# Last weighted sums of a mixture-of-experts layer in three pairs of PSUM banks, and the roots of all norms with scale and epsilon on ScalarE

## The diff under test

The last combine goes into three pairs of banks, one for each row tile, so that TensorE no longer waits for an addition between two tiles; VectorE adds all three tiles before it turns to the norms. In all nine norm chains ScalarE's root takes the raw sum with a scale of 1/1024 and a bias of epsilon, and the multiply-add on VectorE is gone.

```diff
+        LAST = (CB, GB, DB)
...
-            for i in range(3):
-                combine(blocks, i)
+            pe.wait_ge(S("osb_ready"), blocks + 1)
+            pe.wait_ge(S("pt_ready"), blocks + 1)
+            pe.wait_ge(S("added"), 6 * blocks + 2)
+            pe.sem_inc(S("combine_go"), 1)
+            for i, (t0, n) in enumerate(TILES):
+                for hf in range(2):
+                    s64 = slice(SLOT * hf, SLOT * hf + SLOT)
+                    mm = pe.matmul(psum[0:n, LAST[i] + hf, :], pt[s64, t0:t0 + n], osb[s64, :], start=True, stop=True)
+                mm.then_inc(S("combined"), 1)
...
+            def deviation(i, n, k):
+
+                act.wait_ge(S("ss"), 3 * k + i + 1)
+                nc.scalar.activation(st[0:n, 6 + i:7 + i], st[0:n, i:i + 1], ACT.Sqrt, bias=st[0:n, 13:14], scale=1.0 / D).then_inc(S("rms"), 1)
...
-                act.wait_ge(S("ms"), i + 1)
-                nc.scalar.activation(st[0:n, 6 + i:7 + i], st[0:n, 3 + i:4 + i], ACT.Sqrt).then_inc(S("rms"), 1)
+                if i == 0:
+                    act.wait_ge(S("eps_set"), 1)
+                deviation(i, n, 0)
...
-                dve.wait_ge(S("ss"), 3 * k + i + 1)
-                v.tensor_scalar(st[0:n, 3 + i:4 + i], st[0:n, i:i + 1], 1.0 / D, EPS, ALU.mult, ALU.add).then_inc(S("ms"), 1)
                 dve.wait_ge(S("rms"), 3 * k + i + 1)
...
+            v.memset(st[:, 13:14], EPS).then_inc(S("eps_set"), 1)
             scaled(0)
...
             def last_adds(i):
-                add(blocks, i)
+                n = TILES[i][1]
+                dve.wait_ge(S("combined"), 3 * blocks + (i + 1))
+                for hf in range(2):
+                    x = acc[0:n, i, hf * 512:(hf + 1) * 512]
+                    v.tensor_tensor(x, x, psum[0:n, LAST[i] + hf, :], ALU.add).then_inc(S("added"), 1)
                 dve.wait_ge(S("added"), 6 * blocks + (2 * i + 4))
                 dve.sem_inc(S("acc_ready"), 1)
 
-            last_adds(0)
-            last_adds(1)
+            for i in range(3):
+                last_adds(i)
             for i, (t0, n) in enumerate(TILES):
-                if i == 1:
-                    last_adds(2)
                 inv = inverse_rms(i, n, 2)
```

More of the change, by code:

```diff
@@ L1088, in root @@
                 nc.scalar.activation(rest[0:n, i, :], acc[0:n, i, :], ACT.Square, accum_out=st[0:n, i:i + 1]).then_inc(S("ss"), 1)
-                act.wait_ge(S("ms"), 4 + i)
-                nc.scalar.activation(st[0:n, 6 + i:7 + i], st[0:n, 3 + i:4 + i], ACT.Sqrt).then_inc(S("rms"), 1)
+                deviation(i, n, 1)
             root(0)
@@ L1123, in _ @@
                 nc.scalar.activation(square2[0:n, i, :], acc[0:n, i, :], ACT.Square, accum_out=st[0:n, i:i + 1]).then_inc(S("ss"), 1)
-                act.wait_ge(S("ms"), 7 + i)
-                nc.scalar.activation(st[0:n, 6 + i:7 + i], st[0:n, 3 + i:4 + i], ACT.Sqrt).then_inc(S("rms"), 1)
+                deviation(i, n, 2)
             act.wait_ge(S("states_stored"), 160)
```

## What the kernel has to compute

```python
def rmsnorm(x, w):
    xf = x.astype(jnp.float32)
    xf = xf * lax.rsqrt(jnp.mean(xf * xf, axis=-1, keepdims=True) + EPS)
    return (xf * w.astype(jnp.float32)).astype(x.dtype)

def encoder_step(x, states, params):
    ...
    mix, (hr, hi, C, n, m) = mixer(rmsnorm(x, norm_mix[l]), ...)
    x = x + mix
    ff = moe(rmsnorm(x, norm_moe[l]).reshape(bsz * L, D_MODEL), w_router[l], ...)
    x = x + ff.reshape(bsz, L, D_MODEL)
    y = rmsnorm(x, norm_final)
```

## Where the time went without the edit

| what | value |
|---|---|
| time, median of 3 runs | 1308.88 us (1308.01 to 1310.18) |
| the profiled execution, its own time | 1307.82 us |
| the profiled execution, its span | 1306.1 us |
| TensorE matmuls busy | 1247.9 us, 96% |
| VectorE busy | 467.4 us, 36% |
| ScalarE busy | 168.2 us, 13% |
| GpSimd busy | 255.1 us, 20% |
| chain that ended last, by engine | PE 71%, SPq 10%, DVE 9%, DMA 4%, ACT 3%, issue 2% |
| moved by the DMA queues | 440.89 MB, mean 338 GB/s; 422 GB/s in most slices of the loop |

### Its profile

One profiled execution on the slowest core, in us unless ns is written; L12 is line 12 of the kernel. 1 busy time (PEld: TensorE's weight loads), 2 busy tenths in 40 slices (PEclk: granted clock), 3 DMA queues, 4 the chain that ended last, 5 costly groups with the idle time before them and its releaser, 6 DMA issues.

```text
span 1306.1 us, 22600 instructions
## 1 busy us (share of the span) xinstructions
PE 1247.9 (96%) x7932; PEld 566.5 (43%) x7933; DVE 467.4 (36%) x931; ACT 168.2 (13%) x299; POOL 255.1 (20%) x444
## 2 busy tenths in 40 slices
PE   7999999999599999999999999999999999999995
PEld 4666666667443333343333334333333343333332
DVE  5758757231732222232222223222222232222224
ACT  3651015102300000000000000000000000000002
POOL 1067760000421111112111111111111112111100
PEclk9999999999699999999999999999999999999998
DMA  8323331497379999999999999999999999999994
GB/s 223 97 65 97 97 97 65 132 319 302 146 295 417 421 421 423 422 422 422 422 422 422 422 422 422 422 422 422 422 422 422 422 422 423 422 422 422 423 422 182
DMA packets 97120, 440.89 MB, mean 338 GB/s; under 512 B 16100, under 2 KB 45312, under 8 KB 47936
## 3 DMA queue, kind: packets, MB, share of 16 engines
q1 hardware_dynamic: 94720, 439.31, 83.5%
q10 hardware_dynamic: 2368, 1.15, 0.3%
HBM read 437.97 MB, written 1.87 MB: 337 GB/s over the span
## 4 chain that ended last, share of the span: by engine, by line
PE 71%; SPq 10%; DVE 9%; DMA 4%; ACT 3%; issue 2%; POOL 0%; DVEq 0%; POOLq 0%; ACTq 0%
PE psum L828 27%; PE psum L866 14%; PE psum L491 13%; SPq L367 9%; PE psum L808 6%; DMA big<-in_w_gate_up_dram 4%; PE psum L747 3%; PE psum L469 2%; DVE m L1647 1%; DVE m L1650 1%; DVE m L1644 1%; PE psum L503 1%; ACT m L1114 1%; PE psum L590 1%; PE psum L838 1%
## 5 line engine op out<-in xcount | busy, mean ns | idle before, releaser
L828 PE MATMUL psum<-big,m 128*64 128x512 f32 x2048 | 474.0, 597 | 2.2 <-DVE m L1627 1.1
L1634 DVE TENSOR_TENSOR acc<-acc,psum 128x512 f32<-128x512 f32 (+1 forms) x198 | 126.9, 681 | 584.1 <-PE psum L808 584.1
L828 PEld LDWEIGHTS psum<-big,m 128*64 128x64 f32 x2048 | 137.4, 136 | 304.5 <-issue 277.0
L866 PE MATMUL psum<-big,m 128*64 128x512 f32 x1024 | 226.8, 595 | 0.0
L491 PE MATMUL psum<-big,m 128*128 128x320 f32 x576 | 167.3, 446 | 2.5 <-PE psum L491 0.9
L1232 POOL COPY m<-uT 96x64 bf16 x32 | 7.5, 234 | 675.7 <-PE psum L852 675.4
L491 PEld LDWEIGHTS psum<-big,m 128*128 128x128 f32 x576 | 109.6, 195 | 54.1 <-issue 13.6
L866 PEld LDWEIGHTS psum<-big,m 128*64 128x64 f32 x1024 | 71.3, 137 | 134.2 <-issue 129.5
L808 PE MATMUL psum<-m 64*128 64x512 f32 (+1 forms) x396 | 110.0, 632 | 3.9 <-DVE acc L1634 2.9
L1114 ACT ACTIVATE m<-m 128x512 f32<-128x512 f32 x32 | 20.2, 630 | 581.6 <-DVE m L1644 581.6
L794 PE MATMUL psum<-m 128*128 128x64 bf16 x2376 | 76.8, 195 | 5.6 <-POOLq L1228 5.6
(11 more groups left out here) (257 smaller groups left out, 818.1 us busy)
## 6 DMA issues: line engine op xcount, KB each, us to landing
big<-in_w_gate_up_dram SPq DMA_DIRECT2D x256, 1024.0 KB, 22.8
big<-in_w_down_dram SPq DMA_DIRECT2D x128, 1024.0 KB, 24.5
m<-in_w_in_dram SPq DMA_DIRECT2D x18, 1024.0 KB, 5.4
m<-in_w_s_glu_dram SPq DMA_DIRECT2D x8, 512.0 KB, 4.0
m<-in_w_out_dram SPq DMA_DIRECT2D x4, 1024.0 KB, 11.0
acc<-in_x_prompt_dram SPq DMA_DIRECT2D x4, 512.0 KB, 5.3
m<-in_w_ml_out_dram SPq DMA_DIRECT2D x2, 1024.0 KB, 5.0
out_dram<-acc SPq DMA_DIRECT2D x2, 512.0 KB, 2.6
```

What stands on the lines that cost most here:

```text
L828: mm = pe.matmul(psum[SLOT * hf:SLOT * hf + SLOT, GB + gu, :], xeT[:, c, :], big[:, base:base + 512], start=(c == 0), stop=(c == GU_CHUNKS ...
L866: mm = pe.matmul(psum[SLOT * hf:SLOT * hf + SLOT, DB, :], hT[:, m, half, :], big[:, base:base + 512], start=False, stop=(c == DN_CHUNKS - ...
L1634: v.tensor_tensor(x, x, psum[0:n, CB + hf, :], ALU.add).then_inc(S("added"), 1)
```

## On the chip

The kernel needs nearly the same time, 0.3% less.

The kernel with the change takes 1304.53 us, the median of 9 runs (1302.26 to 1305.93). The kernel before, timed in 9 runs, takes 1307.74 us (1306.85 to 1310.18). The ratio is 0.997 with a 95% interval from 0.9962 to 0.9978: the change makes the kernel faster, by 3.2 us between the medians, and by 3.9 us (2.9 to 5.0 us) by the ratio and its interval.

What follows compares the result with a forecast made beforehand. The prediction took the tail as bound by VectorE waiting for sums and norms, the loop as paced by TensorE and the weight stream; gains of 2.1 + 0.6 + 0.3 = 3.0 us gave 1305.9 us, range 1303.9 to 1308.6 us.

Steps and rivals of the forecast that it cites:

- the first norm: Ahead of the loop: the third tile's root stood 2.87 us idle; some 0.4 us come off, 0.3 counted to the end.
- the second norm: Ahead of the loop: each root waits 0.22 us for VectorE's multiply-add; three tiles give back about 0.6 us.
- The tail, VectorE's row: Kernel's end: additions, hand-overs, reciprocals and multiplies take 8.7 us instead of 10.97 us; last multiply ends 2.3 us sooner.
- ScalarE's roots are ready in time: In the tail: ScalarE squares the tiles during VectorE's additions, so its roots are ready in time; no separate size given.
- The tail, the stores: After the last multiplies: three stores follow every 1.5 us and the last may queue, so 0.2 us is taken off.
- The term of 2.1 us: Tail's total gain: last multiply 2.3 us sooner, less 0.2 us for the stores.
- The way to a slower time: VectorE's router operations beside GpSimd: three more stretched by 2.1 us each, giving 1312 us; chance of slower 0.05.
- The sum and the base: Whole kernel: 2.1 + 0.6 + 0.3 = 3.0 us sooner, giving 1305.9 us.

## Afterwards

### Why the prediction was wrong in two steps, and where it was right

The main cause of the measured gain is the tail: from ScalarE's last copy out of PSUM to VectorE's last multiply it takes 10.71 us, where it took 12.98 us, 2.27 us of the 3.2 us between the medians (1307.74 and 1304.53 us). Two parts of the change share it. With three pairs of banks and old roots the tail took 11.97 us, 1.0 us less; the new roots on top of that took off 1.26 us more. With the new roots alone and one pair of banks it took 11.79 us when TensorE's clock held. The additions in a row had no part: the whole change with the old order had a tail of 10.70 us. The rest are the first norm with 0.4 us and the second with 0.2 us.

Two steps of the prediction failed. It gave the second norm 0.6 us, taking the 0.22 us that each of three roots waits for VectorE's multiply-add as wholly won; the runs show 0.2 us, a third of that, because the new root itself takes 0.30 us instead of 0.20 us, a cost that the prediction put at nothing. And it took its 3.0 us from 1308.88 us, the median of three runs, where nine runs give 1307.74 us: its 1305.9 us lie only 1.8 us below that, and the change gave 3.2 us by the medians and 3.9 us by the ratio. The two errors pull in opposite directions, and the second is the larger. A third term, the clock in the tail, was left out.

- **The tail, VectorE's row.** The prediction counted six additions of 0.64 us, three hand-overs, three reciprocals and three multiplies: 8.7 us from first addition to last multiply instead of 10.97 us. It came to 8.70 us. The path was right; that the figure is so exact is partly luck, as the hand-overs took 0.61 us instead of 0.45 us and the reciprocals with their gaps 0.41 us instead of 0.6 us. "ScalarE's roots are ready in time" held too: they are because the multiply-add on VectorE is gone, and with the multiply-add left in, each multiply came 1.80 us behind the one before instead of 1.38 us.
- **The tail, the stores.** The prediction took off 0.2 us for three stores that crowd. From the last multiply to the end of the span it is 3.4 us before and after: nothing was lost. The term of 2.1 us should have been 2.3 us.
- **The second norm: the mis-sized term.** The stretch of the second norm and the router takes 52.6 us in every trace with new roots and 52.8 us in every trace with old ones. A root that takes scale and a column of epsilons lasts 0.30 us, one without 0.20 us, so of the 0.43 us from VectorE's multiply-add to its reciprocal 0.33 us remain between the start of the new root and the reciprocal: each round trip gives 0.1 us, not 0.2. That would be 0.3 us for three, but the second tile's multiply on VectorE went from 1.58 to 1.68 us. It now begins 0.60 us before an instruction of GpSimd ends instead of 0.50 us; that this is what stretches it was not tried. The Trainium skill (ScalarE: Activation LUTs, What ACT_TABLE_LOAD costs) says that each pointer operand of 128 x 1 adds about 93 ns to an activation; the 0.10 us here agree.
- **The first norm.** The prediction saw 0.4 us at the start and let 0.3 us reach the end. The first large matmul came 0.41 us sooner, counted from the first transpose, and all of it reached the second norm: less half of the time at the lower level of the clock, the mixer lasts 288.3 us in all eight traces (the kernels before and after and six in between), paced by TensorE.
- **The way to a slower time** was router operations of VectorE stretched further by GpSimd. Three of them took 4.39 us against 4.38 us: it did not happen, as both engines' work moved forward together.
- **The sum and the base.** 2.3, 0.4 and 0.2 us make 2.9 us; the prediction had 3.0 us. That the two sums are so close is luck: the second norm was 0.4 us too large, and the stores and the first norm together made it 0.3 us too small. The base of 1308.88 us stood 1.1 us above the median of nine runs, and that is most of what lies between 1305.9 us and the measured 1304.53 us. Another 23 runs of the kernel before had a median of 1308.40 us, so such a median itself moves by as much as half a microsecond and more.
- **What the prediction lacked: the clock in the tail.** With one pair of banks TensorE waits 1.47 us for additions between two tiles. In two of three kernels with one pair and nothing else for TensorE to do the clock fell among these sums, which then took 1.9 to 2.1 us instead of 1.1 us a tile. It cost 1.34 us in the one case that was measured against a run whose clock held (13.13 and 11.79 us). With three pairs the sums are over in 2.99 us, and in none of four traces was one of them slowed. How often the clock falls early is told only indirectly, by the mean granted clock of each timed run. It was 0.985 or less in 21 of 23 runs of the kernel before, in 3 of 12 runs with three pairs, additions in a row and old roots, and in none of 9 runs with the whole change. The profiled run of the kernel before, whose clock held through the sums, has 0.986, and the one with the additions in a row through one pair, whose clock fell early, 0.983. The first two kernels are the same up to the tail, so this speaks for an early fall in most runs of the kernel before, which would lead from 2.9 us towards the 3.9 us of the ratio. Where in those runs the clock was low is not on record, so this last part is argued and not shown.

The profiled executions themselves differ by 5.6 us, and 2.7 us of that are not the change's: 1.4 us are TensorE's clock in the mixer, 1.0 us the loop, and 0.3 us lie ahead of the first large matmul, where the clock and the arrival of the first data differ. With the old start of the program the clock rose for good at 20.8, 21.2, 19.7 and 18.9 us, with the new roots at 17.8, 19.8, 18.4 and 11.8 us. The one at 11.8 us is the profiled run after the change. It also rose early in one kernel with the old start, at 12.1 us, to fall again at 15.5 us, and in one with the new roots, at 11.5 us, to fall again at 14.9 us. So the change is not what brings the early rise.

The loop ends by the weight stream, at 422 GB/s in both. In the last blocks TensorE waits for weights. In the kernel before two chunks of 1.05 MB were used up in 4.98 us (1204.89 to 1209.87), which is 421 GB/s, while earlier, and still at 1201.93 us after the change, it took 4.64 us for two:

```profile
1204.89 3.99 PE L828 MATMUL psum<-big,m 128*64 128x512 f32 x16
...
1209.87 3.97 PE L828 MATMUL psum<-big,m 128*64 128x512 f32 x16
```

```profile
1201.93 3.65 PE L830 MATMUL psum<-big,m 128*64 128x512 f32 x16
...
1206.57 3.96 PE L830 MATMUL psum<-big,m 128*64 128x512 f32 x16
```

In all eight traces the last packets of the weights start 4.1 to 4.2 us before ScalarE's last copy, so the end of the loop follows the end of the stream. From the start of the loop (the 1721st matmul) to the last copy the eight traces lie between 928.1 and 930.2 us, and the kernel with the new roots alone, whose program ahead of the loop is that of the change, had the longest. What sets the 2 us between them is open.

### What to carry to other kernels

When one engine's serial row of short instructions sets an end, add up that row with the instructions that stand between two of its steps. Here a scale-and-add of 0.15 us on the path of a norm cost 0.4 us each time in the tail, where the root could run ahead once it no longer needed VectorE, and in sum about as much as the missing PSUM banks. In the second norm, where the reciprocal waits for the root in either form, it cost 0.1 us each time, since the new root is itself 0.1 us longer: ask what the replacement costs before counting a wait as won. Free banks at the end of a kernel let the matmuls run ahead at once, and in the four traces with them no sum ran at the lower level of the clock; the order in which the consumer takes the banks then hardly matters. And compare two traces by the same instructions, stage by stage, before giving a difference of spans to a change: here 2.7 us of 5.6 us came from executions, not from code. A base of three runs was off by 1.1 us, a third of the effect, so time the kernel before often enough for the size of change that is forecast.

### What the runs showed of the hardware

- The same first matmuls of the mixer took 0.50 us each to about 20.8 us in one execution, and 0.25 us from 14 us on in another; in the four kernels with the old start the lasting rise came anywhere from 18.9 to 21.2 us, and in the four with the new one from 11.8 to 19.8 us. TensorE had begun its work at 7.7 to 8.8 us in all of them. The Trainium skill (TensorE: Matmul & The Clock Gate, What's actually happening) calls the point of the rise variable from run to run of one kernel; the traces agree, with up to 8.0 us between two whose code is the same up to there.
- Between 69.9 and 87.2 us every trace has one or two stretches at the lower level of the clock, 3.4 to 6.8 us in all, although TensorE is busy nearly all the time there (19.85 of 20 us from 60 to 80 us in the trace after the change). What brings them on was not tried.
- The time lost to the lower level is half its length: taking that half off brings the mixer of all eight traces, 291.7 to 293.5 us long, to 288.3 to 288.4 us.
- With a scale and a column of epsilons ScalarE's square root of 128 x 1 took 0.29 to 0.30 us in the four traces that have it so, without them 0.20 us in the other four.
